# Loading each 2 MB block of expert weights as two transfers, one per half of the partitions

### What is the reference?

```python
for e in range(N_EXPERTS):            # 32
    gate = jnp.minimum(hf @ w_gate[e] + b_gate[e], SWIGLU_LIMIT)
    up = jnp.clip(hf @ w_up[e] + b_up[e], -SWIGLU_LIMIT, SWIGLU_LIMIT)
    act = gate * jax.nn.sigmoid(SWIGLU_ALPHA * gate) * (up + 1.0)
    y = y + combine[:, e:e + 1] * (act @ w_down[e] + b_down[e])
```

### What was edited?

Each load of a slot is issued as two transfers, one for partitions 0 to 63 and one for partitions 64 to 127, 1 MB each, both on the same queue. Both count up the slot's semaphore by 16, and TensorE waits for 32 per load instead of 16. The very last load is not changed.

```diff
                 i, _ = place_of(n)
-                sp.dma_start(slot[i][:, :, :].rearrange("p c n -> p (c n)"), src).then_inc(slot_in[i], 16)
+                for half in range(2):
+                    r = slice(half * P // 2, (half + 1) * P // 2)
+                    sp.dma_start(slot[i][r, :, :].rearrange("p c n -> p (c n)"), src[r, :]).then_inc(slot_in[i], 16)
...
                 def arrived(j):
                     i, turns = place_of(n0 + j)
-                    pe.wait_ge(slot_in[i], 16 * (p * arrivals(i) + later + (turns + 1)))
+                    pe.wait_ge(slot_in[i], 32 * (p * arrivals(i) + later + (turns + 1)))
                     return slot[i]
```

### What did one profiled run look like?

One profiled execution on the slowest core, in us unless ns is written; L12 is line 12 of the kernel. 1 busy time (PEld: TensorE's weight loads), 2 busy tenths in 40 slices (PEclk: granted clock), 3 DMA queues, 4 the chain that ended last, 5 costly groups with the idle time before them and its releaser, 6 DMA issues.

```text
span 1225.1 us, 15428 instructions
## 1 busy us (share of the span) xinstructions
PE 1142.7 (93%) x6235; PEld 595.5 (49%) x6235; DVE 361.2 (29%) x767; ACT 236.1 (19%) x389; POOL 9.9 (1%) x18
## 2 busy tenths in 40 slices
PE   7999999999999999999989999898898989898996
PEld 6998998975434333433434333334243434343342
DVE  4446666543122212212122322121221212121212
ACT  5444456432110111101010110101000101010102
POOL 0000000000000000000000000000000000000000
PEclk9999999999999999999999999999999999999999
DMA  9956435567999999999999999999999999999992
GB/s 298 288 173 186 145 117 177 202 258 290 428 427 428 427 429 430 426 428 427 427 426 427 427 427 428 427 426 429 427 428 429 427 428 427 428 427 428 428 425 109
DMA packets 61139, 448.38 MB, mean 366 GB/s; under 512 B 4264, under 2 KB 32478, under 8 KB 36374
## 3 DMA queue, kind: packets, MB, share of 16 engines
q1 hardware_dynamic: 58778, 439.92, 87.0%
q0 software_dynamic: 1472, 5.51, 1.8%
q10 hardware_dynamic: 828, 2.02, 0.4%
HBM read 446.33 MB, written 1.11 MB: 365 GB/s over the span
## 4 chain that ended last, share of the span: by engine, by line
PE 64%; DMA 30%; DVE 2%; issue 1%; ACT 1%; SPq 0%; DVEq 0%; ACTq 0%
DMA slot<-in_w_up 30%; PE psum L1013 25%; PE psum L1050 8%; PE psum L953 5%; PE psum L701 5%; PE psum L703 5%; PE psum L702 5%; PE psum L771 2%; PE psum L968 1%; PE psum L976 1%; PE psum L1014 1%; PE psum L799 1%; PE psum L806 1%; PE psum L784 1%; DVE guT L1347 1%
## 5 line engine op out<-in xcount | busy, mean ns | idle before, releaser
L1013 PE MATMUL psum<-slot,xT 128*64 128x512 f32 x1024 | 450.0, 593 | 31.8 <-DMA slot<-in_w_up 29.6
L1014 PE MATMUL psum<-slot,xT 128*64 128x512 f32 x1024 | 450.5, 594 | 0.0
L1013 PEld LDWEIGHTS psum<-slot,xT 128*64 128x64 f32 x1024 | 137.4, 137 | 313.5 <-issue 298.7
L1050 PE MATMUL psum<-slot,guT 128*64 128x512 f32 x1024 | 237.2, 605 | 26.4 <-ACT xT L655 26.4
L1341 DVE COPY gu<-psum 128x512 f32<-128x512 f32 x32 | 33.4, 1043 | 567.1 <-PE psum L1014 567.1
L1050 PEld LDWEIGHTS psum<-slot,guT 128*64 128x64 f32 x1024 | 73.6, 138 | 164.3 <-issue 154.4
L1014 PEld LDWEIGHTS psum<-slot,xT 128*64 128x64 f32 x1024 | 137.4, 137 | 0.3
L671 ACT COPY gu<-psum 128x512 f32<-128x512 f32 x32 | 34.1, 1066 | 407.9 <-PE psum L1014 407.9
L1104 DVE TENSOR_TENSOR pieces<-raw,pieces 128x2048 fp32r<-128x2048 f32 x32 | 73.3, 2292 | 72.1 <-ACT pieces L506 72.1
L701 PE MATMUL psum<-hT_hi,pieces 128*128 128x256 f32 x296 | 84.7, 286 | 0.0
L702 PE MATMUL psum<-hT_lo,pieces 128*128 128x256 f32 x296 | 83.7, 283 | 0.0
(11 more groups left out here) (178 smaller groups left out, 935.9 us busy)
## 6 DMA issues: line engine op xcount, KB each, us to landing
slot<-in_w_gate SPq DMA_DIRECT2D x64, 2048.0 KB, 34.8
slot<-in_w_up SPq DMA_DIRECT2D x64, 2048.0 KB, 37.1
slot<-in_w_down SPq DMA_DIRECT2D x63, 2048.0 KB, 35.9
raw<-in_w_in SPq DMA_DIRECT2D x23, 1024.0 KB, 5.8
raw<-in_w_branch_a SPq DMA_DIRECT2D x4, 1024.0 KB, 5.3
raw<-in_w_out SPq DMA_DIRECT2D x4, 1024.0 KB, 4.9
windows<-bias_table POOLq DMA_DIRECT2D x8, 384.0 KB, 4.5
windows<-bias_table POOLq DMA_DIRECT2D x4, 576.0 KB, 7.1
```

The costliest lines, as they stand in the source:

```text
L1013: mm(bank(GU + nb)[0:CAP, :], x_k, gate[:, c, cols], start=k == 0, stop=k == KC - 1)
L1014: done = mm(bank(GU + nb)[CAP:P, :], x_k, up[:, c, cols], start=k == 0, stop=k == KC - 1)
L1050: done = mm(bank(DOWN)[half * CAP:(half + 1) * CAP, :], hidden[:, k, :], down[:, c, half * BANK:(half + 1) * BANK], start=k == 0, stop=k = ...
```

### What were the times without the change?

| what | value |
|---|---|
| time, median of 3 runs | 1230.53 us (1229.05 to 1230.85) |
| profiled execution: its own time / its span | 1227.52 us / 1225.1 us |
| PE busy | 1142.7 us (93% of the span) |
| DVE busy / ACT busy | 361.2 us (29%) / 236.1 us (19%) |
| moved by DMA | 448.38 MB, mean 366 GB/s |
| granted TensorE clock, mean | 0.991 |

### Faster or slower?

Change in run time: +72.2%.

| what | before | after |
|---|---|---|
| time, median of 4 runs | 1229.79 us (1227.47 to 1230.85) | 2118.2 us (2112.17 to 2122.93) |
| ratio of the times | | 1.7219, 95% interval 1.7191 to 1.7247 |
| profiled execution's span | 1225.1 us | 2120.7 us |
| moved by DMA | 448.38 MB | 448.46 MB |
| PE busy | 1142.7 us | 1316.4 us |

The account below looks back on a forecast made before the run. The prediction took the DMA engines to bound the kernel from about 306 us on. 182 loads paying 4.91 us more add 894 us to 1230, giving 2124, softened to 2110 us; range 1450 to 2180.

Parts of the forecast that it names:

- The bound: From about 306 us to the end the DMA engines bound the kernel, with share 1.01 at 427 GB/s in 420 to 830 us.
- The sum: 182 loads each pay 4.91 us more, 894 us, on top of 1230 us: 2124 us, softened to 2110 us.
- The term for a load: In the saturated stretch each half takes 4.91 us, one after the other, so each of 182 loads pays 4.91 us more.
- The term put at nothing: The first ten loads fill the ring mostly before the saturated stretch, so no added time was counted for them.
- The extra issues: 191 added issues of about 0.33 us on a sequencer that mostly waits, so issuing is off the path.
- The step that was worded wrongly: At the upper bound the transfer rate follows the partitions a transfer spans, so each half load takes 4.91 us.
- The rival: Engines drift apart within the queue of six loads and serve all partitions: within 0.2%, at 1230 us; chance 0.12.
- slight softening: Engines that get out of step work on different halves of loads, which takes the 2124 us down to 2110 us.

### Why was the prediction right?

**The main cause, shown.** The kernel was already bound by its weight transfers, and a transfer into 64 neighbouring partitions is written at half the rate: 215 GB/s instead of 427, 1.22 us for a 16 KB packet instead of 0.617. Both halves go one after the other through one queue over the same 16 engines, so a 2 MB load takes 9.7 us instead of 4.9. With the same number of transfers, of the same size, and the same reads from HBM, but written to the even and then to the odd partitions, the kernel took 1229.75 us against 1229.35 us before. With the even and the odd rows read as well, so that every row lands in its own partition, it took 1231.19 us. These pairs go through the one queue one after the other too, so that order alone costs nothing.

**The bound.** The prediction took the stretch from 306 us on to be bound by DMA (share 1.01, 427 GB/s, while TensorE was busy 95% of 420 to 830 us). It was: halving the rate moved the time nearly in full, and TensorE's waits for weights rose from 29.6 us to 752.6 us (684.5 for the up halves, 68.1 for the down halves).

**The sum.** The prediction added 4.91 us for each of 182 loads, 894 us, and left out the ten loads issued ahead. That gave 2124 us, which it took down to 2110 us for engines out of step. Measured were 888 us more, 2118.2 us. That it is this close is partly luck. The term for a load was a little too large: in the two profiled executions, whose spans differ by 896 us, a load landed every 4.98 us before and every 9.76 us after, so that the 181 loads behind the first ten cost 865 us (the 182nd is the last one, which the change does not touch). The term put at nothing was too small: the tenth load landed at 332.8 us instead of 297.2, so the loads issued ahead cost 36 us, since the transfers run near their limit from 265 us on instead of 306. The two errors nearly cancel.

**The extra issues.** The prediction put 191 further issues of 0.33 us each off the path, since SyncE mostly waited. Their size was wrong: the 382 issues took 1263 us in all, 3.3 us each, behind transfers that were already waiting. That they are off the path was right, as the DMA engines had work throughout (share 1.01). With the cut by columns, which has the same number of transfers, the kernel took 1243.93 us against 1229.49 us, and the rate of 421 against 427 GB/s accounts for 12.7 of these 14.4 us; there packets were 8 KB instead of 16. With even and odd partitions, where packets stay at 16 KB, the time stayed within 2 us of the kernel before. So the issues and semaphore counts themselves cost nothing that shows here.

**The step that was worded wrongly.** The prediction said that the rate follows the partitions a transfer spans, and let 64 of 128 give half. With four transfers of 32 neighbouring partitions the rate did not fall again: 2119.11 us and 215 GB/s. And 64 partitions spread over all 128 ran at the full rate, which fits the word "spans" but not a count. What matters is which partitions are written: 32 neighbours are already written as fast as 64. The figure for halves came out right because every one of these wordings gives one half there; in that, it was luck.

The Trainium skill, "SBUF — State Buffer", section "Door 1: The DMA port swizzle (why `[64,N]` ≈ `[32,N]`)", has an account of this: partitions 0 to 31 and 0 to 63 both reach 8 of 16 ports, about 218 GB/s. The trace agrees, with 215 to 216 GB/s for both. That the limit is ports is the account of the Trainium skill; the runs show the rates and that the place written decides.

**The rival.** It had engines drift apart within the queue, so that some write one half of the partitions while others write the other, all partitions are served, and the time stays at 1230 us. The drift came, and the gain did not. The trace of the changed kernel has 16 semaphore counts for each transfer, read here as one from each engine. For the load that landed at 1710 us, seven of the 32 counts come 12.0 to 11.0 us before the last one, sixteen 7.2 to 4.9 us before it, and nine in the last 1.6 us. So seven engines were about 5.9 us ahead of the other nine. This lead had grown to 5 us at 1417 us and was 7 us at the end, a whole half load (4.87 us) and more. For most of this time the two groups thus wrote different halves, and still the slices stand at 215 to 217 GB/s. By this reading that way to 1230 us is refuted, and the "slight softening" that the prediction gave it is not seen in the rate either. If engines that hold each other up stay side by side in the drift, that would explain it; no run shows it.

A transfer put in once, which held up eight engines by 2.6 us, left the rate at 214 GB/s while the lag lasted, and the kernel took 2105.66 us. With blocks of 16 partitions, though, the rate climbed from 126 to 221 GB/s while the engines drifted apart. Why it climbs there and not with halves stays open; the trace does not say which engine writes which partitions.

### What carries over to other kernels?

When a kernel is bound by transfers, cut a load along the free dimension, or by every second partition, not into blocks of neighbouring partitions: here the same 2 MB took 9.7 us in two blocks of 64 and 4.9 us as even and odd partitions. Judge transfers by GB/s and by time per packet; a DMA share of 1.01 stood in the profile of the full rate and of half the rate alike. A cut by columns was nearly free (1.1% here), and what it cost went with the shorter packets; that these are the cause was not tested apart.

### What did the runs show of the hardware?

- TensorE's granted clock fell once it had to wait for weights: 1.00 in 420 to 830 us before, 0.78 after. The windows view of the changed kernel shows one such wait; the matmuls stop at 1003.3 us, and the next come at 1017.0:

```profile
1004.00:1008.00 4.00, 0.00 (x0) 0.00 (x0) 0.00 (x0) 0.00 (x0) 0.00 (x0) 0.96 0.99 213
1008.00:1012.00 4.00, 0.00 (x0) 0.00 (x0) 0.00 (x0) 0.00 (x0) 0.00 (x0) 0.50 1.04 221
...
1016.00:1020.00 4.00, 3.00 (x8) 1.12 (x10) 0.00 (x0) 0.00 (x0) 0.00 (x0) 0.50 0.99 209
1020.00:1024.00 4.00, 4.00 (x18) 1.34 (x16) 0.00 (x0) 0.00 (x0) 0.00 (x0) 0.84 1.05 225
1024.00:1028.00 4.00, 4.00 (x28) 2.37 (x25) 0.00 (x0) 0.00 (x0) 0.00 (x0) 1.00 0.97 209
```

  The clock goes to half (1.2 of 2.4 GHz) during the idle time, and the first matmuls after it run at that level: 1.06 us each, then 0.59 us (timeline of the same stretch).

```profile
1017.87 1.06 PE L1015 MATMUL psum<-slot,xT 128*64 128x512 f32 x1
...
1021.73 0.59 PE L1015 MATMUL psum<-slot,xT 128*64 128x512 f32 x1
```

  The further 174 us of PE's busy time lie in the matmuls on the weights, whose mean went from 593 to 730 ns for the gate and up halves, and a reader might take them for a cause. They are a consequence: TensorE still waits 752.6 us for weights, and the transfers never pause.
- The instruction that issues a transfer took 0.36 us in the mean of 191 before and 3.3 us in the mean of 382 after, with about 16 transfers of 1 MB in flight. With the cut by columns it took 1.8 us at 421 GB/s and about ten in flight, but with even and odd partitions 0.6 us with about 13 in flight. So it is neither the reduced rate alone nor the number of transfers alone. A queue that is full would fit, but no run shows how much it holds. It cost nothing here, as the engines had work throughout.
